# State-space stage of a hybrid decoder layer: another order of the products in a chunk, other PSUM banks for the states, and no copy of z

## What was changed

The states now go to BANK_O, after the product with the old state was read from there. z is no longer copied: VectorE multiplies y by it in PSUM (BANK_X), and the next x is turned only after that. On TensorE a chunk is now: x, product with the state, an earlier y, the next C·B, z, product within the chunk, states, the other half of an earlier y. The norm of a chunk is taken in the next one, and its rounding halves are written a chunk later too. The decays are made two chunks ahead in the loop, where it was three. The loads of `xc` wait for the product within the chunk (`s_yd`) where they waited for the one with the state.

```diff
--- before.py
+++ after.py
@@ -319,7 +319,6 @@
             yssq = over("yssq", [P, TT, 2])
             ystd = over("ystd", [P, TT, 2])
             yrs = over("yrs", [P, TT, 2])
-            zt = over("zt", [P, 2, DS])
             yt = over("yt", [P, 2, DS])
             yn = over("yn", [P, 2, DS])
             assert ys_at[0] <= dd_at
@@ -332,8 +331,8 @@
             s_sn, s_dg, s_h0 = sem("norm_w_loaded"), sem("d_diagonals_ready"), sem("state_zeroed")
             s_cbp, s_xt, s_zt, s_yo, s_st, s_ytr = (sem("cb_done"), sem("x_transposed2"), sem("z_transposed"),
                                                    sem("y_off_done"), sem("states_done"), sem("y_transposed"))
-            s_zc, s_bt, s_rel, s_ee, s_ysq, s_sd2, s_hi = (sem("z_copied"), sem("b_token_ready"), sem("decay_clipped"),
-                                                          sem("decay_ready"), sem("y_squared"), sem("y_std"), sem("y_rounded"))
+            s_yd, s_bt, s_rel, s_ee, s_ysq, s_sd2, s_hi = (sem("y_diag_done"), sem("b_token_ready"), sem("decay_clipped"),
+                                                           sem("decay_ready"), sem("y_squared"), sem("y_std"), sem("y_rounded"))
             s_a, s_b, s_hst, s_ysm, s_xd, s_xdd, s_yz, s_cbm, s_m, s_rs, s_yn, s_lo = (
                 sem("y_off_scaled"), sem("state_decayed"), sem("state_updated"), sem("y_summed"), sem("xd_ready"),
                 sem("xdd_ready"), sem("y_gated"), sem("cb_masked"), sem("m_ready"), sem("y_rstd"), sem("y_normed"), sem("y_split"))
@@ -363,7 +362,7 @@
                                  cst_d[H * j:H * j + H, :].rearrange("(a h) l -> a (h l)", a=1).broadcast_to((P, H * P))
                                  ).then_inc(s_csb[j % 3], 16)
                     if j >= 3:
-                        sp.wait_ge(s_yo, j - 2)
+                        sp.wait_ge(s_yd, j - 2)
                     if j > 0:
                         sp.dma_start(xc[:, j % 3, :, :], xbc_d[:, :, cols].rearrange("a p n -> p a n")).then_inc(s_ch[j % 3], 16)
                     if j >= 2:
@@ -399,18 +398,17 @@
                 last.then_inc(s_cbp, 1)
 
             def pe_x(pe, j):
-                pe.wait_ge(s_hst, j + 1)
                 if j == 0:
                     pe.wait_ge(s_x5, 16)
                     pe.wait_ge(s_x6, 1)
-                    pe.wait_ge(s_zc, 1)
+                else:
+                    pe.wait_ge(s_yz, j)
                 for q in range(CT):
                     last = pe.transpose(ps[:, BANK_X + q * P:BANK_X + (q + 1) * P], xc[:, j % 3, q, :], ident[:])
                 last.then_inc(s_xt, 1)
 
             def pe_z(pe, j):
-                if j > 0:
-                    pe.wait_ge(s_xd, j + 1)
+                pe.wait_ge(s_xd, j + 1)
                 pe.wait_ge(s_zl[j % 2], 16 * (j // 2) + 16)
                 for q in range(CT):
                     last = pe.transpose(ps[:, BANK_X + q * P:BANK_X + (q + 1) * P], zc[:, j % 2, q, :], ident[:])
@@ -427,8 +425,9 @@
                         at = BANK_Y + q * P
                         pe.matmul(ps[:, at:at + P], xc[:, j % 3, q, :], diagd[:, q, :], start=True, stop=False)
                         for r in range(2):
-                            pe.matmul(ps[:, at + r * HD:at + (r + 1) * HD], ee[:, j % 3, 2 * q + r, :], xd[:, 2 * q + r, :],
-                                      start=False, stop=(r == 1))
+                            last = pe.matmul(ps[:, at + r * HD:at + (r + 1) * HD], ee[:, j % 3, 2 * q + r, :], xd[:, 2 * q + r, :],
+                                             start=False, stop=(r == 1))
+                last.then_inc(s_yd, 1)
 
             def pe_off(pe, j):
                 pe.wait_ge(s_hst, j + 1)
@@ -441,9 +440,9 @@
             def pe_states(pe, j):
                 pe.wait_ge(s_xdd, j + 1)
                 pe.wait_ge(s_bt, j + 1)
-                pe.wait_ge(s_zc, j + 1)
+                pe.wait_ge(s_a, j + 1)
                 for g in range(2):
-                    last = pe.matmul(ps[:, BANK_X + 512 * g:BANK_X + 512 * g + 512], btok[:, j % 2, g, :],
+                    last = pe.matmul(ps[:, BANK_O + 512 * g:BANK_O + 512 * g + 512], btok[:, j % 2, g, :],
                                      xdd[:, 8 * g:8 * g + 8, :].rearrange("p h d -> p (h d)"), start=True, stop=True)
                 last.then_inc(s_st, 1)
 
@@ -460,35 +459,24 @@
                 pe.wait_ge(s_pad, XT)
                 pe.wait_ge(s_csr, 3)
                 pe_cb(pe, 0)
-                pe_z(pe, 0)
-                pe_cb(pe, 1)
-                pe_x(pe, 0)
-                pe_diag(pe, 0)
-                pe_off(pe, 0)
                 for j in range(TT):
+                    pe_x(pe, j)
+                    pe_off(pe, j)
+                    if j > 1:
+                        pe_y(pe, j - 2, 1)
+                    if j + 1 < TT:
+                        pe_cb(pe, j + 1)
+                    pe_z(pe, j)
+                    pe_diag(pe, j)
+                    if j + 1 < TT:
+                        pe_states(pe, j)
                     if j > 0:
-                        pe_z(pe, j)
                         pe_y(pe, j - 1, 0)
-                    pe_states(pe, j)
-                    if j + 2 < TT:
-                        pe_cb(pe, j + 2)
-                    if j + 1 < TT:
-                        pe_x(pe, j + 1)
-                    if j > 0:
-                        pe_y(pe, j - 1, 1)
-                    if j + 1 < TT:
-                        pe_diag(pe, j + 1)
-                        pe_off(pe, j + 1)
+                pe_y(pe, TT - 2, 1)
                 for g in range(2):
                     pe_y(pe, TT - 1, g)
 
             def ssd_scalar(act):
-                def copy_z(j):
-                    act.wait_ge(s_zt, j + 1)
-                    if j >= 2:
-                        act.wait_ge(s_yz, j - 1)
-                    act.activation(zt[:, j % 2, :], ps[:, BANK_X:BANK_X + DS], ACT.Copy).then_inc(s_zc, 1)
-
                 def copy_b(j):
                     act.wait_ge(s_cbp, j + 1)
                     if j >= 2:
@@ -501,10 +489,9 @@
                     if g == 0:
                         act.wait_ge(s_csb[j % 3], 16 * (j // 3) + 16)
                         if j >= 3:
-                            act.wait_ge(s_yo, j - 2)
+                            act.wait_ge(s_yd, j - 2)
                     for h in range(8 * g, 8 * g + 8):
-                        ins = act.activation(ee[:, j % 3, h, :], csb[:, j % 3, h, :], ACT.Relu, scale=-1.0,
-                                             bias=css[:, j, h:h + 1])
+                        ins = act.activation(ee[:, j % 3, h, :], csb[:, j % 3, h, :], ACT.Relu, scale=-1.0, bias=css[:, j, h:h + 1])
                     ins.then_inc(s_rel, 1)
                     act.wait_ge(s_rel, 2 * j + g + 1)
                     e = ee[:, j % 3, 8 * g:8 * g + 8, :].rearrange("p h l -> p (h l)")
@@ -527,26 +514,25 @@
                 for g in range(2):
                     decay(0, g)
                 copy_b(0)
-                for s, n in ((s_zs, NA), (s_ys, NA), (s_ms, CHUNKS), (s_xs, XT), (s_cst, 1)):
-                    act.wait_ge(s, 16 * n)
-                copy_z(0)
-                copy_b(1)
-                for j in (1, 2):
-                    for g in range(2):
-                        decay(j, g)
+                for g in range(2):
+                    decay(1, g)
                 for j in range(TT):
+                    if j > 1:
+                        round_y(j - 2, 0)
                     if j > 0:
-                        copy_z(j)
-                        round_y(j - 1, 0)
-                    if j + 3 < TT:
-                        decay(j + 3, 0)
+                        squares(j - 1)
+                    if j > 1:
+                        round_y(j - 2, 1)
+                    if j + 1 < TT:
+                        copy_b(j + 1)
                     if j + 2 < TT:
-                        copy_b(j + 2)
-                    if j > 0:
-                        round_y(j - 1, 1)
-                    squares(j)
-                    if j + 3 < TT:
-                        decay(j + 3, 1)
+                        for g in range(2):
+                            decay(j + 2, g)
+                    if j == 0:
+                        act.wait_ge(s_ys, 16 * NA)
+                round_y(TT - 2, 0)
+                squares(TT - 1)
+                round_y(TT - 2, 1)
                 for g in range(2):
                     round_y(TT - 1, g)
 
@@ -565,7 +551,9 @@
 
                 def x_dt(j):
                     dve.wait_ge(s_xt, j + 1)
-                    dve.wait_ge(s_xdd, j)
+                    if j > 0:
+                        dve.wait_ge(s_xdd, j)
+                        dve.wait_ge(s_yd, j)
                     dve.tensor_tensor(xd[:], heads(ps[:, BANK_X:BANK_X + DS]), per_head(dtt, j), ALU.mult).then_inc(s_xd, 1)
 
                 def lower(j, g):
@@ -577,41 +565,48 @@
                 dve.memset(hst[:], 0.0).then_inc(s_hst, 1)
```

(66 more changed lines are left out.)

## What the kernel has to compute

```python
def ssd_chunked_scan(x, dt, a, bm, cm):
    ...
    xd = (x.astype(jnp.float32) * dt[..., None]).reshape(bsz, nc, q, ng, r, hp)
    ...
    decay_in = jnp.exp(segsum(da))
    cb = jnp.einsum("bclgn,bcsgn->bcgls", cm, bm)
    y_diag = jnp.einsum("bcgls,bgrcls,bcsgrp->bclgrp", cb, decay_in, xd)
    decay_states = jnp.exp(da_cs[..., -1:] - da_cs)
    states = jnp.einsum("bclgn,bgrcl,bclgrp->bcgrpn", bm, decay_states, xd)
    chunk_decay = jnp.exp(da_cs[..., -1])
    def step(h, inp):
        s_c, d_c = inp
        return h * d_c[..., None, None] + s_c, h
    ...
    y_off = jnp.einsum("bclgn,bcgrpn,bgrcl->bclgrp", cm, prev, jnp.exp(da_cs))
    return (y_diag + y_off).reshape(bsz, seq, nh, hp)

def ssd_group(z, xbc, dt_raw, conv_w, conv_b, a_log, dt_bias, d_skip, norm_w):
    ...
    y = ssd_chunked_scan(xs, dt, a, bm, cm)
    y = y + d_skip.astype(jnp.float32)[:, None] * xs.astype(jnp.float32)
    y = y.reshape(bsz, seq, D_SSD) * jax.nn.silu(z.astype(jnp.float32))
    yg = y.reshape(bsz, seq, SSD_GROUPS, D_SSD // SSD_GROUPS)
    yg = yg * lax.rsqrt(jnp.mean(yg * yg, axis=-1, keepdims=True) + EPS)
    return (yg.reshape(bsz, seq, D_SSD) * norm_w.astype(jnp.float32)).astype(z.dtype)
```

## The kernel as it stood

| | us |
|---|---|
| time before, median of 3 runs (lowest, highest) | 2772.84 (2768.67, 2785.26) |
| the profiled execution, time and span | 2781.55, 2779.8 |
| PE busy in the span | 2544.1 |
| DVE busy in the span | 1300.3 |
| ACT busy in the span | 604.0 |
| POOL busy in the span | 311.3 |

### One profiled run, no edit

One profiled execution on the slowest core, in us unless ns is written; L12 is line 12 of the kernel. 1 busy time (PEld: TensorE's weight loads), 2 busy tenths in 40 slices (PEclk: granted clock), 3 DMA queues, 4 the chain that ended last, 5 costly groups with the idle time before them and its releaser, 6 DMA issues.

```text
span 2779.8 us, 30546 instructions
## 1 busy us (share of the span) xinstructions
PE 2544.1 (92%) x11860; PEld 1525.4 (55%) x11860; DVE 1300.3 (47%) x1514; ACT 604.0 (22%) x859; POOL 311.3 (11%) x505
## 2 busy tenths in 40 slices
PE   4999999999999787899999499999999898999894
PEld 3577888888768665678887233333333333333331
DVE  4379999999766657544324411211121121111114
ACT  4122222222212365332334000000000000000003
POOL 0000000000111122010000011111111011111112
PEclk8999999999999889999999699999999999999997
DMA  9933333333677632755553999999949999799986
GB/s 335 317 116 98 98 106 98 98 110 108 216 227 235 222 114 62 255 177 154 196 159 134 402 409 416 352 402 406 410 143 393 410 408 356 282 416 401 413 322 254
DMA packets 233452, 710.93 MB, mean 256 GB/s; under 512 B 26266, under 2 KB 120618, under 8 KB 184790
## 3 DMA queue, kind: packets, MB, share of 16 engines
q1 hardware_dynamic: 186624, 555.56, 52.0%
q0 software_dynamic: 36736, 123.18, 14.4%
q10 hardware_dynamic: 9996, 30.86, 3.0%
HBM read 657.60 MB, written 70.86 MB: 262 GB/s over the span
## 4 chain that ended last, share of the span: by engine, by line
PE 35%; DMA 21%; DVE 2%; issue 1%; ACT 0%; POOL 0%; ACTq 0%; DVEq 0%; POOLq 0%; SPq 0%
DMA ring<-in_w_down_dram 18%; PE ps L1701 14%; PE ps L1715 7%; PE ps L1921 4%; PE ps L1923 4%; PE ps L1922 4%; DMA wraw_o<-in_w_out_dram 1%; PE ps L1724 1%; PE ps L1641 1%; DVE tmp L2167 0%; PE ps L1733 0%; DMA xrow<-h_d,tix 0%; DVE hidT L2460 0%; PE ps L1936 0%; PE ps L1666 0%
## 5 line engine op out<-in xcount | busy, mean ns | idle before, releaser
L1701 PE MATMUL ps<-ring,xT 128*64 128x512 f32 x3136 | 697.7, 601 | 40.9 <-DMA ring<-in_w_up_dram 39.5
L1701 PEld LDWEIGHTS ps<-ring,xT 128*64 128x64 f32 x3136 | 231.2, 139 | 499.3 <-issue 494.5
L1715 PE MATMUL ps<-ring,hidT 128*64 128x512 f32 x1568 | 349.2, 596 | 13.5 <-DVE hidT L2460 7.2
L747 PE MATMUL ps<-hh,wih 128*128 128x512 f32 x1056 | 330.7, 394 | 6.1 <-DVE wil L735 6.1
L2455 DVE TENSOR_TENSOR hb<-ps,gsl 128x256 f32<-128x256 f32 x49 | 20.8, 425 | 663.9 <-ACT gsl L2130 663.9
L747 PE MATMUL ps<-hh,wil 128*128 128x512 f32 x1056 | 331.3, 394 | 0.0
L747 PE MATMUL ps<-hl,wih 128*128 128x512 f32 x1056 | 329.5, 393 | 0.0
L1119 DVE SCALAR_TENSOR_TENSOR acc<-u,vcur,acc 128x1024 f32<-128x1024 f32 x240 | 308.3, 1284 | 7.8
L2130 ACT ACTIVATE gsl<-ps 128x256 f32<-128x256 f32 x49 | 18.8, 384 | 1079.5 <-PE ps L1701 1079.5
L1715 PEld LDWEIGHTS ps<-ring,hidT 128*64 128x64 f32 x1568 | 107.4, 137 | 221.6 <-issue 190.4
L747 PEld LDWEIGHTS ps<-hh,wih 128*128 128x128 f32 x1056 | 198.7, 189 | 54.3 <-DVE wil L735 6.9
(11 more groups left out here) (386 smaller groups left out, 2900.4 us busy)
## 6 DMA issues: line engine op xcount, KB each, us to landing
ring<-in_w_gate_dram SPq DMA_DIRECT2D x128, 1024.0 KB, 31.6
ring<-in_w_up_dram SPq DMA_DIRECT2D x128, 1024.0 KB, 30.2
ring<-in_w_down_dram SPq DMA_DIRECT2D x64, 2048.0 KB
wm<-in_w_mod_dram POOLq DMA_DIRECT2D x88, 512.0 KB, 4.3
wraw_i<-in_w_in_dram SPq DMA_DIRECT2D x72, 512.0 KB, 3.9
wraw_o<-in_w_out_dram SPq DMA_DIRECT2D x128, 256.0 KB, 3.5
wmA<-in_w_mod_dram SPq DMA_DIRECT2D x32, 512.0 KB, 8.3
u<-in_w_mod_dram POOLq DMA_DIRECT2D x24, 512.0 KB, 4.7
```

Of the source, the lines that this page charges most:

```text
L747: last = pe.matmul(ps[:, 1024 * r + 512 * h:1024 * r + 512 * h + 512], w[:, s, k, :], x_[:, t, 512 * h:512 * h + 512], start=(t == 0 and n ...
L1701: last = pe.matmul(ps[BLK * a:BLK * a + BLK, BANK_GU:BANK_GU + FE], xT[:, t, h, :], ring[:, s:s + 2, c0:c0 + FE // 2], start=(q + k == 0), ...
L1715: last = pe.matmul(ps[BLK * a:BLK * a + BLK, BANK_D + 512 * n:BANK_D + 512 * n + 512], hidT[:, t, h, :], ring[:, slot(o, 8 + d), c0:c0 + 512],
```

## Timing with the edit

Run time went down by 1.3%.

The kernel after takes 2744.03 us (median of 4 runs, 2738.9 to 2744.6) against 2774.54 for the kernel before (median of 4, 2768.67 to 2785.26). The ratio is 0.9871, 95% interval 0.985 to 0.9892, so it is faster by 30.5 us by the medians and by about 36 by the ratio. The profiled execution took 2738.9 us, its span is 2737.2.

A forecast was written before the change was run, and what follows sets the result against it. A ring of waits between TensorE, ScalarE and VectorE bounds the state-space chunk: 18.1 to about 15.1 us, 18 us over six; first chunk gains about 2, tail changes little; together about 17 less, 2756 us, range 2743 to 2770.

The forecast's parts named there:

- The place of the gain: State-space stage, about 163 of 2780 us: no engine full, waits cost 5 us a chunk, worst behind ScalarE's copy of z.
- The chunk after the change: State-space chunk: 13.1 us of VectorE's work plus about 2 of waits, about 15.1 where it took 18.1; six give 18.
- TensorE's work: State-space chunk: estimated at 14.6 us, nearly filling the expected 15.1 us.
- The clock: TensorE in the state-space chunks: nearly filled with work, it should keep its clock up; no separate size given.
- The head: First chunk: gains about 2 us, as the product with the state no longer follows the slow first product within the chunk.
- The tail: End of the stage: loses or gains little; the late norm adds some 3 us, the last chunk has no mask.
- The way to the other side: State-space chunks: next x waiting for the gate opens pauses keeping TensorE slow; 20 us a chunk, 2787 us; 0.04 slower by over 1%.

## Looking back

### Why the gain was about double the forecast

The forecast was 17 us less; measured were 30.5 by the medians and about 36 by the ratio. The main cause of the measured gain is that two waits left the state-space chunk. First, z, the chunk's states and the next x no longer share one pair of PSUM banks. Before, these three stood in a row on TensorE, each behind the reader of the one before it: the states waited for ScalarE's copy of z, and the next x for VectorE's update of the state. Second, ScalarE no longer waits for the decay rows ahead of its other work.

In the old kernel the bank choice alone (the states in the banks of the product with the old state, so that the next x no longer waits for the update) gave 13.5 us, loading the decay rows a chunk earlier alone gave 9.6, and the two together 27.2. Most of the change's gain is thus had without its new order of products, without dropping the copy and without the late norm. In the changed kernel, with the states alone put back into the pair of banks of x and z, the time was 2775.6 us: 31.6 over the changed kernel's 2744.0, and as long as the kernel before. That run shows how much the change leans on the free banks, but not what the old sharing cost, since its states wait for the gate, where the old ones waited for the copy.

Point by point:

- **The place of the gain: right.** The prediction put the loss into waits around the state-space chunk and not into any engine's work, the worst of them behind the copy of z, and expected what the stage saves to pass whole through the barrier. The stage fell from 163.8 to 126.3 us in the profiled executions, 37.5 less; the ratio of all runs puts the gain at 35.8 (30 to 42), which agrees. The prediction did not ask why z's copy came late.
- **The chunk after the change: mis-sized, and the step that failed.** The prediction took 13.1 us of VectorE's work and about 2 us of waits, 15.1 in all, so 3.0 us less in each of six chunks, 18 in all. Measured, from the first update of the state to the seventh, were 13.3 us a chunk and 28.8 us over the six. VectorE's work was right, 13.1 us. The waits were 0.34 us for the product with the old state and 0.35 for the copy of B, 0.7 together and not 2. Another 0.4 us is that a VectorE operation of 1.22 us can be followed by the next after 1.13, and the sum of durations counts that overlap. Of the 20.6 us by which the stage's gain exceeded the 17 that were forecast, 10.8 are from here, 4.5 from the head, which is the stage up to the first update, and 5.3 from the tail, behind the seventh.
- **TensorE's work: over-estimated, without a row behind it.** The prediction gave 14.6 us a chunk; the changed kernel's windows show 12.5 to 12.6 busy. No working is shown for it, so where the 2 us come from is open. Two ways of reading the old trace would lead toward it. The matmuls of C·B and the turning of B stood behind a pause in one of its chunks and took 0.7 us more than in the new one, where they take 0.61 and 0.38:

```profile
1059.38 1.06 PE L395 MATMUL ps<-xc 128*128 128x128 f32 x4
1060.24 0.64 PE L398 MATMUL ps<-ident,xc 128*128 128x128 f32 x2
```

  And the durations of neighbouring matmuls overlap: in the new kernel the product with the old state lasts 1.98 us, and the next operation starts 1.82 after it began. The number did not enter the forecast time, only the reason for the clock.
- **The clock: the direction right, its share of the gain left out.** The prediction said that TensorE would stay at its clock and subtracted nothing for it. In the kernel before the granted clock over the six chunks was 0.89, with chunks of 19.8 to 21.7 us at 0.69 to 0.92 and of 15.1 to 15.9 at 0.98 to 1.00. After the change it was 1.00 in all six. The first of them shows the most: 21.7 us at 0.69 before, and the same with the rows loaded early, against 12.6 at 1.00. The Trainium skill, page "TensorE: Matmul & The Clock Gate", section "What's actually happening", has two levels of that clock, 1.2 and 2.4 GHz, and puts the lower one with an idle array. The traces agree on the levels: four state matmuls took 1.94 us at full clock and 3.75 behind a pause of 3.7 us. An idle array is not the whole of it here, as the granted clock was 0.50 also in stretches in which TensorE was busy 6.00 of 6.00 us.
- **A cause that was not named: the wait for the decay rows.** In the old six chunks ScalarE waited 13.4 us for rows that were asked for only about 6 us earlier, and z's copy stood behind those waits in its queue. Asking for them a chunk earlier in the old kernel gave 9.6 us by itself. The changed kernel makes the decays two chunks ahead where it was three, with the same code for the load, so ScalarE turns to the rows about 12 us after they were asked for and has no such wait in the six chunks. What this is worth inside the changed kernel was not tried; on top of the bank choice in the old kernel the earlier rows gave 13.7 us.
- **The head: 2 us forecast, 6.5 measured.** It fell from 31.4 to 24.9 us. In the new one TensorE's clock was 0.70 (0.60 before), and the first x and the product with the zero state, 3.4 us at the low clock, are made while the next chunk loads, where the old kernel's TensorE stood for 7.9 us. How far each of these counts was not separated; heads of the tried kernels lie between 27.0 and 33.6 us, the two longest with a clock of 0.54 and 0.56.
- **The tail: a loss of about 3 forecast, a gain of 2.3 measured** (23.9 to 21.6 us). The late norm of the seventh chunk fits into the 3.34 us in which VectorE waits for the last product anyway, after it.
- **The way to the other side did not come.** The prediction's case for a slower kernel needed pauses that keep TensorE at its low clock; the pause for the gate is 0.83 us, and the clock stayed at 1.00. With the states back in the banks of x and z it was 2.97 us, and the clock of each chunk 0.87 to 0.90.

The parts of smaller worth: the order of the two products is worth 12.6 us in the changed kernel (2756.6 without it, 14.8 us a chunk), because otherwise scaling, states and update stand in a row behind both products. That price belongs to the changed kernel: the old one with the other banks and the early rows has the old order too, and its chunks take 13.7 us. The dropped copy of z is worth 2.8 us, which is within the scatter. The late norm was not tried by itself.

### What to carry to other kernels

List, for every PSUM bank, who writes it and who reads it in one turn of the loop: a bank that serves three unrelated products ties their readers on other engines into one chain, and moving one of them to a bank that is free at that time can be worth more than work taken out (here 13.5 us against 2.8 for the dropped copy). Before adding up durations, look at the clock at the moment where each was read and at how far neighbours overlap, and when a chain of waits is undone, ask how near to the busiest engine's work (here 12.7 us busy of 13.4) the loop can come. A wait for a load also holds up what stands behind it in the same engine's queue, and through that other engines; issue the load a turn earlier or use it a turn later.

### What the hardware showed that was not expected

- TensorE stayed at the low clock through long busy stretches at the start of the stage. In the kernel before, it was busy 6.00 of 6.00 us at 0.50, twice:

```profile
970.00:976.00 6.00, 6.00 (x31) 6.00 (x29) 1.59 (x2) 5.94 (x16) 0.00 (x0) 0.50 0.83 267
990.00:996.00 6.00, 6.00 (x29) 6.00 (x29) 2.24 (x4) 4.57 (x10) 0.00 (x0) 0.50 0.00 0
```

  The same product within a chunk ran at 1.00 in the later chunks. Why one stretch came up and the other did not is not settled by these runs.
- GpSimd's work can lengthen VectorE's. VectorE's mask of two 1,024-wide halves took 3.68 us where GpSimd's decay of the state overlaps it (1034.96 to 1036.86), and 2.36 us in the kernel before where no GpSimd operation did (at 1011.87):

```profile
1034.96 1.90 POOL L708 TENSOR_TENSOR hst<-hst,dd 128x1024 f32<-128x1024 f32 x1
1035.40 3.68 DVE L550 TENSOR_TENSOR ee<-ee,cbm 128x1024 f32<-128x1024 f32 x2
```

```profile
1011.87 2.36 DVE L564 TENSOR_TENSOR ee<-ee,cbm 128x1024 f32<-128x1024 f32 x2
```

  So about 1.3 us of VectorE's 12.7 in a chunk is this meeting. The Trainium skill, page "SBUF — State Buffer", section "SBUF: two separate sides", says that an operation of VectorE with two SBUF inputs and one of GpSimd that reads it lock each other out for a whole instruction; the trace agrees, as the mask is the longer by about what was left of GpSimd's operation (1.46 us) when it began.
